# The sample's S5 outputs between the token groups of the prompts' second MLP product, and a reordered front

**Profiler page.** The page is one execution under the profiler, slowest core; times in us unless marked ns, Lnnn a source line. Parts: engine busy times, 40 slices in busy tenths (PEclk is TensorE's granted clock), DMA queues, the critical chain, the costliest instruction groups (busy, mean ns, idle before and its releaser), DMA issues.

```text
span 1436.8 us, 20410 instructions; the slowest of 8 cores (1406.5 to 1436.8 us)
## 1 busy us (share of the span) xinstructions
PE 1054.5 (73%) x6583; PEld 554.6 (39%) x6666; DVE 809.5 (56%) x1492; ACT 466.2 (32%) x666; POOL 307.0 (21%) x356
## 2 busy tenths in 40 slices
PE   0366535946499889549997996759998519999994
PEld 0244333434354434235443443624443115444442
DVE  7963468660165778974778436603353982443356
ACT  4254456551152222247773000212221135331000
POOL 3583340962201410000011200220041000005000
PEclk9998856965599989879998998559999658999997
DMA  9868712689867746664434435788536414437315
GB/s 205 167 134 218 146 50 97 117 190 204 238 157 136 134 83 167 146 147 148 88 68 124 88 65 106 264 241 168 109 61 132 98 78 132 88 60 156 64 29 88
DMA packets 84072, 186.50 MB, mean 130 GB/s; under 512 B 40128, under 2 KB 46080, under 8 KB 75520
## 3 DMA queue, kind: packets, MB, share of 16 engines
q0 software_dynamic: 17344, 78.43, 32.1%
q1 hardware_dynamic: 57376, 91.11, 22.5%
q10 hardware_dynamic: 9248, 15.67, 3.0%
HBM read 219.29 MB, written 40.08 MB: 181 GB/s over the span
## 4 chain that ended last, share of the span: by engine, by line
PE 52%; DVE 20%; DMA 10%; issue 9%; ACT 3%; SPq 2%; POOL 2%; DVEq 1%; ACTq 0%; POOLq 0%
PE psum L775 28%; PE psum L1062 11%; PE psum L988 4%; PE psum L1053 4%; SPq L452 2%; DMA Uz<-u 2%; DMA s5wP<-u 2%; PE psum L769 2%; DMA v<-Yg 2%; DVE lnsJ L1408 2%; DVE T1S L1643 2%; DMA Cm<-cmat 2%; DVE xj L1428 1%; DVE xj L1426 1%; DVE xj L1703 1%
## 5 line engine op out<-in xcount | busy, mean ns | idle before, releaser
L775 PE MATMUL psum<-h2T,wring 128*128 128x512 bf16 x1002 | 220.0, 379 | 1.5 <-ACT h2T L1097 0.3
L1062 PE MATMUL psum<-wring,hid 128*128 128x512 bf16 x753 | 166.8, 381 | 13.1 <-DVE hid L1733 12.3
L775 PEld LDWEIGHTS psum<-h2T,wring 128*128 128x128 bf16 x1024 | 100.1, 98 | 120.9 <-issue 0.8
L1733 DVE TENSOR_TENSOR hid<-rl 128x512 bf16<-128x512 f32 x80 | 72.8, 918 | 86.2 <-ACT rl L1370 86.2
L1370 ACT ACTIVATE rl<-psum,bias 128x512 f32<-128x512 f32 x128 | 87.4, 686 | 93.5 <-PE psum L775 87.9
L1062 PEld LDWEIGHTS psum<-wring,hid 128*128 128x128 bf16 x768 | 75.4, 98 | 104.6 <-issue 15.2
L645 POOL DMA_DIRECT2D wring<-w x32 | 17.0, 532 | 456.8 <-PE psum L775 293.8
L775 PE MATMUL psum<-hTP,wring 128*128 128x512 bf16 x367 | 92.0, 395 | 5.3 <-DVE vgT L1663 2.6
L1085 ACT ACTIVATE lnsA<-lnsA,epsT 128x1 f32<-128x1 f32 x32 | 8.8, 291 | 247.4 <-DVE lnsA L1411 246.7
L1749 DVE TENSOR_TENSOR rl<-psum,gate 128x512 f32<-128x512 f32 x32 | 22.0, 688 | 117.2 <-PE psum L1062 81.0
L1528 DVE CAST ZS<-psum 128x512 bf16<-128x512 f32 x24 | 16.4, 690 | 101.9 <-PE psum L840 101.9
(11 more groups left out here) (210 smaller groups left out, 1995.6 us busy)
## 6 DMA issues: line engine op xcount, KB each, us to landing
wring<-w POOLq DMA_DIRECT2D x32, 1024.0 KB, 8.8
wring<-w_ada POOLq DMA_DIRECT2D x12, 1024.0 KB, 14.3
xsl<-xin SPq DMA_DIRECT2D x16, 512.0 KB, 15.9
xj<-xin SPq DMA_DIRECT2D x128, 64.0 KB, 4.2
x1s<-xj SPq DMA_DIRECT2D x16, 512.0 KB, 3.1
xf<-x1s SPq DMA_DIRECT2D x16, 512.0 KB, 8.4
yout<-xf SPq DMA_DIRECT2D x128, 64.0 KB, 2.0
wy<-WYb ACTq DMA_DIRECT2D x16, 256.0 KB, 3.3
```

The lines of the kernel that those rows point to most:

```text
L775: t = e.matmul(b[:], lhsT=wv[:, k, cols], rhs=rhs[:, k, ts], start=(k == 0), stop=(k == nk - 1))
L1062: t = e.matmul(b[:], lhsT=hid[:, 8 * ks + k, tb * 128:(tb + 1) * 128], rhs=wv[:, k, :], start=(ks == 0 and k == 0), stop=(ks == 3 and k == 7))
L1733: e.tensor_tensor(out=hid[:, m, th * 512:(th + 1) * 512], in0=r[:], in1=r[:], op=ALU.mult).then_inc(hid_made, 1)
```

**Timings so far.**

| | before |
|---|---|
| time, median of 3 | 1428.09 us (1424.92 to 1432.61) |
| profiled execution | 1437.9 us |
| its span, slowest core | 1436.8 us (cores 1406.5 to 1436.8) |
| TensorE matmuls busy | 1054.5 us (73%) |
| VectorE busy | 809.5 us (56%) |
| ScalarE busy | 466.2 us (32%) |
| GpSimd busy | 307.0 us (21%) |

**Reference program.**

```python
def token_mixer(h, s0_f, s0_b, grid_w, lp):
    z = h @ lp['w_in'] + lp['b_in']
    ...
    y_f, sf = s5_direction(u_a, s0_f, *[p[0] for p in s5], reverse=False)
    y_b, sb = s5_direction(u_a, s0_b, *[p[1] for p in s5], reverse=True)
    v = jax.nn.gelu(y_f + y_b)
    v = v * jax.nn.sigmoid(v @ lp['w_glu'] + lp['b_glu'])
    ya = v @ lp['w_proj_a']
    yb = pool_mix(u_b, lp['w_pool'], lp['pool_scale'], grid_w) @ lp['w_proj_b']
    merged = jax.nn.sigmoid(g_a) * ya + jax.nn.sigmoid(g_b) * yb
    return merged @ lp['w_out'] + lp['b_out'], sf, sb

def trunk_layer(x, mod, s0_f, s0_b, grid_w, lp):
    h = layer_norm(x) * (1.0 + mod[:, 1]) + mod[:, 0]
    tm, sf, sb = token_mixer(h, s0_f, s0_b, grid_w, lp)
    x = layer_norm(DEEPNORM_ALPHA * x + mod[:, 2] * tm, lp['ln1_g'], lp['ln1_b'])
    h2 = layer_norm(x) * (1.0 + mod[:, 4]) + mod[:, 3]
    f = jnp.square(jax.nn.relu(h2 @ lp['w_mlp1'] + lp['b_mlp1'])) @ lp['w_mlp2'] + lp['b_mlp2']
    x = layer_norm(DEEPNORM_ALPHA * x + mod[:, 5] * f, lp['ln2_g'], lp['ln2_b'])
    return x, sf, sb
```

**Modification.** The prompts' `w2` runs in groups of four token tiles over the four weight tiles, sixteen steps in all, and after steps 5 to 12 one block of the sample's Y is made in two banks of its own. Y's operators come through one slot, which lies where the scan's buffer RS lies, so the first load waits for the scan's last copy. GpSimd adds the second half of the bias earlier, and the last layer norm of the prompts' tiles 4 to 7 moves into the sample's `glu`. In the front, products, transposes and loads change places.

```diff
+Y_AT = 5
...
         use("w1", hf, 0, 64)
-        use("w2", hf, 0, 16)
+        if hf == 0:
+            for step in range(16):
+                banks, turn = (0, 1, 2, 3, 4, 5), step
+                if step % 4 == 0:
+                    use("w2", 0, step, step + 4)
+                if Y_AT <= step < Y_AT + 8:
+                    banks, turn = (6, 7), 0
+                    use("Y", 1, 2 * (step - Y_AT), 2 * (step - Y_AT) + 2)
...
-           [mp.put("s5wS%d" % i, [128, 4, 8, 128], BF16, at(32 + 8 * i)) for i in range(4)]]
+           [mp.put("s5wS", [128, 4, 8, 128], BF16, at(108))]]
...
         def load_y(hf, gb):
-            if gb >= 4:
-                e.wait_ge(*full_at("Y", hf, 2 * (gb - 4) + 1))
+            before = gb - (4 if hf == 0 else 1)
+            if before >= 0:
+                e.wait_ge(*full_at("Y", hf, 2 * before + 1))
...
             if hf == 1:
+                e.wait_ge(kept_s, 32)
+                e.wait_ge(w0_out, 16)
+                for gb in range(8):
+                    load_y(1, gb)
+                e.wait_ge(w2_tile, 4)
+                for gb in range(0, 8, 2):
+                    load_v(1, gb)
+                e.wait_ge(w2_tile, 5)
+                ld(hTr[1][:], dr.hs, hs_in)
                 e.wait_ge(*full_at("w2", 0, 15))
-                for gb in range(4):
-                    load_y(1, gb)
-                for gb in range(8):
-                    if gb + 4 < 8:
-                        load_y(1, gb + 4)
-                    if gb % 2 == 1:
-                        load_v(1, gb - 1)
+                ld(pbT2[:], dr.pbs, pbs_in)
...
-        add_bias(0, xf, gb2, 1, g2_in, 32, xa2_made, 0, 4)
+            if i == tile_no[0, "w2", 4]:
+                add_bias(0, xf, gb2, 1, g2_in, 32, xa2_made, 0, 4)
         load_to(tile_no[1, "pa", 1] + 1)
+        e.wait_ge(w2_tile, 4)
         for gb in range(1, 8, 2):
             load_v(1, gb)
...
+                for grp in range(2):
+                    for ks in range(4):
+                        if grp == 0:
+                            e.wait_ge(*weight_in((hf, "w2", 4 * w + ks)))
+                        wv = weight_view((hf, "w2", 4 * w + ks))
+                        for tb in range(4 * grp, 4 * grp + 4):
...
+                        if grp == 1 and ks < 3:
+                            t.then_inc(w2_tile, 1)
+                        step = 8 * w + 4 * grp + ks
+                        if hf == 0 and Y_AT <= step < Y_AT + 8:
+                            y(1, step - Y_AT, step - Y_AT + 1)
```

The order of TensorE in the front, and its loads:

```diff
         wz(2)
-        w0(1)
         ua(0, 2)
-        z(0, 0)
         wz(3)
         ua(0, 3)
-        z(0, 1)
+        z(0, 0)
+        w0(1)
         ua(0, 4)
         wz(4)
-        w0(2)
+        z(0, 1)
+        ua(0, 5)
+        wz(5)
...
-        ada2(0)
-        ada2(1)
         transposes("A", 1, 0, xs[1], (ln_done["A"], 8))
...
         pooling(0)
-        y(0)
+        ada2(0)
+        ada2(1)
+        y(0, 0, 8)
...
-            if sub in (4, 6, 8):
-                load_to(5 + sub // 2)
-            if sub == 5:
+            if sub == 9:
+                load_to(7)
...
+            if sub == 11:
+                load_to(9)
...
-        store_u(0, 2)
-        load_uz(1)
-        e.wait_ge(*weight_in(("ua", 1)))
-        for q in range(8, 12):
-            load_x(q)
-        store_u(0, 3)
-        load_uz(2)
+        for ct in range(2, 8):
+            store_u(0, ct)
+            load_uz(ct - 1)
+            if ct == 5:
+                for q in range(8, 12):
+                    load_x(q)
+        load_uz(7)
```

More of the change, by code:

```diff
@@ L192, in bank_order @@
     pair("wz", 2)
-    pair("w0", 1)
     ua(0, 2, 3)
-    z(0)
     pair("wz", 3)
     ua(0, 3, 4)
-    z(1)
+    z(0)
+    pair("w0", 1)
     ua(0, 4, 5)
     pair("wz", 4)
-    pair("w0", 2)
[L202 to L206, removed]
-    z(4)
-    ua(0, 7, 8)
-    pair("wz", 6)
+    z(1)
+    ua(0, 5, 6)
+    pair("wz", 5)
+    z(2)
+    ua(0, 6, 7)
+    pair("wz", 6)
+    z(3)
+    ua(0, 7, 8)
+    pair("w0", 2)
+    pair("wz", 7)
+    z(4)
+    z(5)
     pair("w0", 3)
-    z(5)
-    pair("wz", 7)
     z(6)
@@ L215, in bank_order @@
     banks, turn = (0, 1, 2, 3, 4, 5), 0
-    use("ada2", 0, 0, 2)
     use("A", 1, 0, 8)
@@ L227, in bank_order @@
     pooling(0)
+    use("ada2", 0, 0, 2)
     banks, turn = (0, 1, 2, 3, 4, 5, 6, 7), 0
@@ L233, in bank_order @@
     for hf in range(2):
-        if hf == 1:
-            use("Y", 1, 0, 16)
         use("glu", hf, 0, 16)
@@ L251, in bank_order @@
         use("w1", hf, 0, 64)
-        use("w2", hf, 0, 16)
+        if hf == 0:
[6 more added lines that the diff above has]
+                    use("Y", 1, 2 * (step - Y_AT), 2 * (step - Y_AT) + 2)
+            banks, turn = (0, 1, 2, 3, 4, 5, 6, 7), 6
+        else:
+            use("w2", hf, 0, 16)
     return order
@@ L265, in build_program @@
     bub = mp.put("bub", [128, 512], F32)
+    YgS = mp.nc.alloc_sbuf_tensor_at("YgS", [128, 8, 128], BF16, offset=mp.at - 2048)
     bias = mp.put("bias", [128, 136], F32)
@@ L336, in build_program @@
     pq = [mp.put("pq%d" % i, [128, 512], BF16, at(90 + i)) for i in range(2)]
-    Yg = [[mp.put("Yg%d_%d" % (hf, i), [128, 8, 128], BF16, at((56, 64)[hf] + 2 * i)) for i in range(2)] for hf in range(2)]
+    Yg = [[mp.put("YgP%d" % i, [128, 8, 128], BF16, at(56 + 2 * i)) for i in range(2)], [YgS]]
     vT = [mp.put("vT%d" % hf, [128, 8, 1024], BF16, at((92, 16)[hf])) for hf in range(2)]
@@ L470, in load_y @@
         def load_y(hf, gb):
-            if gb >= 4:
-                e.wait_ge(*full_at("Y", hf, 2 * (gb - 4) + 1))
-            sw, s = s5w[hf][gb % 4], s5w_in[gb % 4]
+            before = gb - (4 if hf == 0 else 1)
+            if before >= 0:
+                e.wait_ge(*full_at("Y", hf, 2 * before + 1))
+            sw, s = (s5w[0][gb % 4], s5w_in[gb % 4]) if hf == 0 else (s5w[1][0], s5w_in[0])
             if hf == 1:
@@ L572, in sp @@
             if hf == 1:
-                e.wait_ge(*full_at("w2", 0, 15))
-                for gb in range(4):
-                    load_y(1, gb)
-                for gb in range(8):
-                    if gb + 4 < 8:
-                        load_y(1, gb + 4)
-                    if gb % 2 == 1:
-                        load_v(1, gb - 1)
+                e.wait_ge(kept_s, 32)
[7 more added lines that the diff above has]
+                ld(hTr[1][:], dr.hs, hs_in)
+                e.wait_ge(*full_at("w2", 0, 15))
+                ld(pbT2[:], dr.pbs, pbs_in)
                 e.wait_ge(*full_at("Y", 1, 15))
-                ld(hTr[1][:], dr.hs, hs_in)
-                ld(pbT2[:], dr.pbs, pbs_in)
                 load_gate(1, 1, gb1[1], gb1_in)
@@ L841, in z, with y @@
                     filled(t, "Z", hf, j)
-        def y(hf):
+        def y(hf, lo, hi):
             e.wait_ge(*((kept_p, 8) if hf == 0 else (kept_s, 32)))
@@ L847, in y @@
                 e.wait_ge(scan_p, 128)
-            for gb in range(8):
-                sw = s5w[hf][gb % 4]
-                e.wait_ge(s5w_in[gb % 4], 32 * (gb // 4 + 1) if hf == 0 else 128 + 48 * (gb // 4 + 1))
+            for gb in range(lo, hi):
+                sw = s5w[hf][gb % 4 if hf == 0 else 0]
+                e.wait_ge(*((s5w_in[gb % 4], 32 * (gb // 4 + 1)) if hf == 0 else (s5w_in[0], 128 + 48 * (gb + 1))))
                 banks, parts = [], []
@@ L925, in pe @@
         wz(2)
-        w0(1)
         ua(0, 2)
-        z(0, 0)
         wz(3)
         ua(0, 3)
-        z(0, 1)
+        z(0, 0)
+        w0(1)
         ua(0, 4)
         wz(4)
-        w0(2)
[L935 to L939, removed]
+        z(0, 1)
+        ua(0, 5)
+        wz(5)
+        z(0, 2)
+        ua(0, 6)
+        wz(6)
+        z(0, 3)
+        ua(0, 7)
+        w0(2)
+        wz(7)
         z(0, 4)
-        ua(0, 7)
-        wz(6)
+        z(0, 5)
         w0(3)
-        z(0, 5)
-        wz(7)
         z(0, 6)
@@ L976, in pe @@
             h = (hT[0], hTr[1])[hf]
-            if hf == 1:
-                y(1)
             e.wait_ge(v_in, 512 * (hf + 1))
@@ L1055, in pe @@
                     continue
[L1056 to L1066, removed]
+                for grp in range(2):
[4 more added lines that the diff above has]
+                        for tb in range(4 * grp, 4 * grp + 4):
+                            b = fill("w2", hf, 8 * w + tb) if ks == 0 else bank("w2", hf, 8 * w + tb)
+                            for k in range(8):
+                                t = e.matmul(b[:], lhsT=hid[:, 8 * ks + k, tb * 128:(tb + 1) * 128], rhs=wv[:, k, :], start=(ks == 0 and k == 0), stop=(ks == 3 and k == 7))
+                            if ks == 3:
+                                filled(t, "w2", hf, 8 * w + tb)
+                        if grp == 1 and ks < 3:
[3 more added lines that the diff above has]
+                            y(1, step - Y_AT, step - Y_AT + 1)
     def act():
@@ L1169, in y @@
             for gb in range(8):
-                if gb >= 2:
```

(114 more changed lines are left out.)

**Outcome.** Run time went down by 0.53%.

The changed kernel takes 1425.71 us in the median of 20 runs, the kernel before 1431.28 us in runs beside it; the ratio is 0.9947 with a 95% interval of 0.9926 to 0.9968. That is 7.6 us (0.0053 of 1431.28), where 18 us were forecast. In some executions the cores of one die run slower: the ratio leaves these out (so it is not the quotient of the two medians), and of the changed kernel's profiled execution, where it was cores 0 to 3, the stages are read from cores 4 to 7 alone. Their spans are 1403.4 to 1415.3 us; all other kernels are read from eight cores.

A forecast was written before the change was run, and what follows sets the result against it. Where the change acts, the prediction took waits, not TensorE, as the bound. There 73 us become 22 + 8 + 11 + 22 = 63, saving 10 us; the front saves some 8 us more: 1410 us, range 1388 to 1429.

The forecast's parts named there:

- Y at the product's clock: In the prompts' second MLP product: Y's 37.0 us of matmuls at clock 0.50 shrink to about 22 us at 0.95.
- Scan and slot: In that product: the scan delays emptying of banks, about 8 us; single-slot operator loads lose 1.5 us in seven gaps, 11 us.
- The feared landing of 14.4 us: Strongest counter-case: single-slot loads take the longest landing, each gap costs 7 us, some 40 us more, about 1450 us total.
- The loads of v after the product: GpSimd's half of v waits behind weight loads until the product's last tile: four runs of 4.2 us and a landing, about 22 us.
- the 10 us that were to be saved: Between the prompts' second MLP product and the sample's gate product: 63 us instead of 73 us.
- The front: Before the prompts' gate product: a product between u's store and use, and weight loads moved away, save some 8 us.

**Why the prediction missed the size.**

The kernel became 7.6 us faster (ratio 0.9947) and not 18 us. The main cause: the time saved by making the sample's outputs Y inside the prompts' second MLP product (`w2`) was lost again, because half of the loads of v stood in GpSimd's queue behind weight tiles that wait for that product's end. With those loads issued ahead of the tiles, and the rest of the change kept, the gap between the product and the sample's gate product fell from 32.7 to 2.4 us and the kernel took 1386.74 us (ratio 0.9716). As the change was made, its front alone brought more than the whole gain (ratio 0.9851 by itself), and the move of Y by itself was a loss (1.0107).

- **Y at the product's clock: right.** The forecast was that Y's 37 us of matmuls at a clock of 0.50 shrink to about 22 us. A block takes 2.8 us of TensorE in the product when no wait comes before it (779.36 to 782.12 us on core 4), which is 22 us for eight. The two clocks alone, 0.50 and 0.95, would have given 19.5 us; the forecast does not say what it added.
- **Scan and slot: the sum right by luck.** The forecast put the product with Y at 22 + 8 + 11 = 41 us over the product alone: 8 us because the scan keeps VectorE from emptying the product's banks, and 11 us for the single slot of Y's operators. It was 153.0 - 112.7 = 40.3 us, but the first term was too large and the second too small. TensorE waited 0, 3.8, 0 and 2.3 us for VectorE to empty a bank on the four cores. The slot was thought to cost 1.5 us in each of seven gaps; on core 4 it cost nothing in five and 7.8 us in each of two, 3.4 us of it waiting and the rest at a lower clock (below), 15.6 us in all. The feared landing of 14.4 us did not come: the longest was 9.1 us.
- **The loads of v after the product: the place was right, the size wrong.** The prediction named the queue order and gave it 22 us: four runs of 4.2 us, and a landing of the 5 us that remain. The issues took 16.7 us as said, but the last load took 12.8 to 17.6 us to land on the four cores. The change also moved 3 MB of stored activations ahead of these loads, beside 1 MB of weights of the next stage; that they make the landing long is argued from their order and was not run. 32.7 us in place of 22 took away the 10 us that were to be saved: from the start of the product to the sample's gate product the median core took 185.4 us before and takes 187.3 us now.
- **The stages behind and ahead: missing from the sum.** From the sample's gate product to the end the changed kernel takes 484.7 us (476.9 before); with the front alone changed it was 475.9, so this belongs to the move of Y. Two parts of it are named by the traces. The pause between the gate product and the next one grew from 2.5 to 5.3 us, in the stage in which VectorE now also does the prompts' last layer norm (21.58 us busy in 30, against 10.38 in 31 on a core of before); that the norm is the reason is argued and was not run. And the sample's own second product grew from 110.7 to 114.0 us: the groups of four were applied to it too, the load of its last weight tile is now issued at 1326.4 us, TensorE needs it at 1332.8 us, and waits for it for 3.6 us (core 4); with the old order put back in that product alone it took 111.5 us. The rest, some 2 us, is open. Ahead of the product, 5.1 us more passed between the starts of the two MLP products (120.7 to 125.8). The prediction had seen the earlier bias additions on GpSimd as a delay for the scan alone; they also run while VectorE still squares the last tiles of the hidden layer `hid`. All kernels with the move of Y have this stage at 124.8 to 128.7 us, the one with the front alone at 120.8. The wait of TensorE before the product, 9.98 us on core 4 of the kernel before, grew with the number of moved additions that were done before it started: 12.0 and 12.1 us on cores 5 and 7 with one, 18.4 and 18.2 us on cores 4 and 6 with four. No run changed the additions alone.
- **The front: the direction right, the size far off.** 8 us were forecast, and 22.7 us came with the front alone (390.6 to 367.9 us). The forecast spoke of the wait for u alone. That wait nearly went (27.0 to 1.3 us of idle time on core 4), and with the front alone the prompts' Y started 13.0 us earlier. Besides, that Y took 42.7 us and not 56.5: the loads of its operators were issued some 18 us earlier, and TensorE waited 6.4 us for them in place of 19.9 (medians of the cores). From its end to the gate product 3 us more passed. Which of the reordered loads brought how much was not separated.

So the steps that failed are three terms of the sum: the landing of v, 11 us too small; the stages behind and ahead, put at nothing, 13 us; and the front, 15 us too small. The first two worked against the change, the third for it, and together they leave some 9 of the 18 us. That the kernel became faster at all, as forecast, is owed to the front and not to the move of Y, to which the forecast gave 10 of its 18 us.

VectorE and GpSimd, core 4 of the changed kernel, show the collision of the additions with VectorE (start, length, instruction, in brackets the idle time before and what ended it). GpSimd's additions:

```profile
704.40 9.27 POOL L727 TENSOR_TENSOR xf<-xf,gb 128x1024 f32<-128x1024 f32 x4
...
721.99 4.83 POOL L727 TENSOR_TENSOR xf<-xf,gb 128x1024 f32<-128x1024 f32 x2 [3.75 <-DMA xf<-x1s]
729.78 4.68 POOL L727 TENSOR_TENSOR xf<-xf,gb 128x1024 f32<-128x1024 f32 x2 [2.96 <-DMA xf<-x1s]
```

VectorE in the same time:

```profile
704.62 9.61 DVE L1759 TENSOR_TENSOR hid<-rl 128x512 bf16<-128x512 f32 x1 [0.75 <-ACT rl L1383]
...
721.98 0.29 DVE L1651 TENSOR_TENSOR T1S<-RS,AA 128x128 f32<-128x128 f32 x1
722.19 2.43 DVE L1652 TENSOR_TENSOR T2S<-RS,BB 128x128 f32<-128x128 f32 x1
724.73 2.24 DVE L1654 TENSOR_TENSOR T1S<-T1S,T2S 128x128 f32<-128x128 f32 x1
...
732.19 2.82 DVE L1759 TENSOR_TENSOR hid<-rl 128x512 bf16<-128x512 f32 x1
```

An elementwise product of 0.69 us took 9.61 us beside four additions, and a step of the scan of 0.28 us took 2.43 us beside one. The Trainium skill, "SBUF — State Buffer", section "SBUF: two separate sides", says that a GpSimd instruction that reads SBUF and a VectorE instruction with two inputs in SBUF exclude each other for the whole instruction; the trace agrees, with 2.43 us in place of 0.28. The first four additions and their 9.61 us are no part of the change: the kernel before has them too (first line below). The other four are those that the change moved here, and the last square of `hid`, on which the product waits, is one of the instructions that they hold up (2.82 us in place of 0.69). The start of the product, before and after, with TensorE's idle time ahead of it:

```profile
751.66 9.61 DVE L1733 TENSOR_TENSOR hid<-rl 128x512 bf16<-128x512 f32 x1 [0.78 <-ACT rl L1370]
774.14 2.29 PE L1062 MATMUL psum<-wring,hid 128*128 128x512 bf16 x5 [9.98 <-DVE hid L1733]
...
735.48 43.94 PE L1073 MATMUL psum<-wring,hid 128*128 128x512 bf16 x188 [18.36 <-DVE hid L1759]
```

**What to carry to other kernels.**

When a producer is moved ahead of a long stage, follow every step between it and its consumer through the queue that issues it: an issue that stands behind a transfer waiting for the end of that stage is moved to the end of the stage, however early its data are ready (32.7 us here, 2.4 after one change of order). Price the landing by what will be issued ahead of the loads after the change, not by the old median: 17.9 us in place of 5.5 for GpSimd's half of v (core 4 of either kernel). And a loop shared by two halves changes both: check what the order of one does to the release of the other's buffers.

**What the runs showed of the hardware.**

A short wait cost more than itself. The windows of core 4 of the changed kernel around one of the two waits for the operator slot (stretch, length, busy time and count of PE, PEld, DVE, ACT and POOL, granted clock, DMA share, GB/s):

```profile
782.00:789.00 7.00, 6.95 (x35) 3.04 (x33) 0.00 (x0) 1.75 (x3) 0.00 (x0) 1.00 0.92 197
789.00:792.50 3.50, 0.20 (x1) 0.00 (x0) 0.00 (x0) 0.00 (x0) 0.53 (x1) 0.85 0.92 276
792.50:797.50 5.00, 4.87 (x40) 3.98 (x42) 0.00 (x0) 0.60 (x1) 0.00 (x0) 0.50 0.97 159
797.80:801.00 3.20, 3.20 (x8) 1.20 (x8) 0.00 (x0) 0.34 (x1) 0.00 (x0) 0.50 0.80 202
801.00:806.00 5.00, 5.00 (x23) 2.17 (x22) 3.57 (x6) 0.00 (x0) 0.00 (x0) 0.93 0.58 162
```

TensorE was busy at a granted clock of 1.00 (2.4 GHz), idled for 3.4 us, and came back at 0.50 (1.2 GHz), at which it stayed for the whole block of Y and the first matmuls of the next step. The block took 5.2 us (792.57 to 797.78) in place of 2.8, and the 31 matmuls after it 8.80 us; after the blocks without a wait 31 matmuls took 6.85 us. So a wait of 3.4 us cost 3.4 + 2.4 + 1.95 = 7.8 us.
